# Two temporaries for the post-norm, and cross-attention of the prompt in two blocks of 256 tokens

### What is the reference?

```python
def cross_attn(h, mem_k, mem_v, w_xq, w_xo):        # 4 heads of 256 channels
    q = (h @ w_xq).reshape(B, L, XA_HEADS, XA_DH)
    s = jnp.einsum('blhd,bmhd->bhlm', q, mem_k).astype(jnp.float32) * (XA_DH ** -0.5)
    p = jax.nn.softmax(s, axis=-1).astype(h.dtype)
    o = jnp.einsum('bhlm,bmhd->blhd', p, mem_v).reshape(B, L, D_MODEL)
    return o @ w_xo

def layer(...):
    m, s_gla_new, s_ret_new = mixer_block(rmsnorm(x, g_pre_mix), ...)
    x = x + rmsnorm(m, g_post_mix)
    x = x + rmsnorm(cross_attn(rmsnorm(x, g_pre_xa), mem_k, mem_v, w_xq, w_xo), g_post_xa)
    hf = rmsnorm(x, g_pre_ffn)
    x = x + rmsnorm(jnp.square(jax.nn.relu(hf @ w_up)) @ w_down, g_post_ffn)
```

### What was edited?

In the post-norm after the mixer and after the cross-attention the temporary alternates between two buffers (in the mixer, the second is a buffer of the mixer that is no longer used there). For the prompt groups the query projection is done in two blocks of 256 tokens, and the attention calls its helper for each head and each block; the exponentials and the reciprocals of the two blocks lie in the two halves of the same tensors, with a buffer of the scheduler for each half. The sample group keeps its blocks.

```diff
-                    t1x_ap = t1x.t
+                    t1y = TB(BS[1]["gg"].t[:, 0:4, :].rearrange("p t d -> p (t d)"), "t1y")
+                    t1y.b = BS[1]["gg"].b
...
-                    post_norm_add(p, "g_post_mix", i, xs.bl[i], t1x)
+                    post_norm_add(p, "g_post_mix", i, xs.bl[i], t1x if i % 2 == 0 else t1y)
...
+                tmpx2 = sb([128, D], F32, stack=ph)
...
-                for (c0, n) in nblocks:
+                for (c0, n) in (nblocks if has_s else [(0, 256), (256, 256)]):
                     for c in range(8):
                         p = ps()
                         feat_proj(sl, c * 128, h2T, c0, n, p)
...
-                def attend(segs, c0, n, KT_of, V_of, rdk):
-                    for h in range(4):
+                pTbufs = [Buf("pTb0"), Buf("pTb1")]
+                rbufs = [Buf("rec0"), Buf("rec1")]
+
+                def attend(segs, c0, n, KT_of, V_of, rdk, heads=(0, 1, 2, 3), pcol=0, blk=0):
+                    pb_ = pTbufs[blk]; rb_ = rbufs[blk]
+                    for h in heads:
...
-                        S.op("act", lambda e, psc=psc: e.activation(out=pTb.t[:, :, 0:n], in_=psc.t[:].rearrange("p (m t) -> p m t", m=2)[:, :, 0:n],
-                                                                      func=AF.Exp, scale=1.0 / 16.0), reads=[psc.b], writes=[pTb.b])
+                        S.op("act", lambda e, psc=psc: e.activation(out=pTb.t[:, :, pcol:pcol + n], in_=psc.t[:].rearrange("p (m t) -> p m t", m=2)[:, :, 0:n],
+                                                                      func=AF.Exp, scale=1.0 / 16.0), reads=[psc.b], writes=[pb_])
...
-                        S.op("dve", lambda e, pden=pden: e.reciprocal(out=rec.t[:, 0:n], in_=pden.t[:, 0:n]), reads=[pden.b], writes=[rec.b])
+                        S.op("dve", lambda e, pden=pden: e.reciprocal(out=rec.t[:, pcol:pcol + n], in_=pden.t[:, 0:n]), reads=[pden.b], writes=[rb_])
...
-                    attend([(0, 512)], 0, 512,
-                           lambda si, c, mc: KTp.t[:, c, mc * 128:(mc + 1) * 128],
-                           lambda si, mc, col: Vp.t[:, mc, col:col + 128], [KTp.b, Vp.b])
+                    for h_ in range(4):
+                        for blk_ in range(2):
+                            attend([(0, 256)], blk_ * 256, 256,
+                                   lambda si, c, mc: KTp.t[:, c, mc * 128:(mc + 1) * 128],
+                                   lambda si, mc, col: Vp.t[:, mc, col:col + 128], [KTp.b, Vp.b],
+                                   heads=(h_,), pcol=blk_ * 256, blk=blk_)
...
-                    post_norm_add(p, "g_post_xa", i, xs.bl[i], tmpx)
+                    post_norm_add(p, "g_post_xa", i, xs.bl[i], tmpx if i % 2 == 0 else tmpx2)
```

More of the change, by code:

```diff
@@ L936, in _build_body @@
                     t1x.b = gg.b
-                    t1x_ap = t1x.t
+                    t1y = TB(BS[1]["gg"].t[:, 0:4, :].rearrange("p t d -> p (t d)"), "t1y")
+                    t1y.b = BS[1]["gg"].b
                 else:
                     t1x = sb([128, D], F32, stack=ph)
-                    t1x_ap = t1x.t[:]
+                    t1y = t1x
                 if _os.environ.get("KDBG_SBUF"):
@@ L993, in attend @@
                                         out=pov.t[:, dc * 512 + so:dc * 512 + so + sw], lhsT=V_of(si, mc, h * 256 + dc * 128),
[L994 to L997, removed]
@@ L998, in attend @@
-                        S.op("dve", lambda e, pden=pden: e.reciprocal(out=rec.t[:, 0:n], in_=pden.t[:, 0:n]), reads=[pden.b], writes=[rec.b])
+                                        rhs=pTb.t[:, mc, pcol + so:pcol + so + sw], start=(mc == 0), stop=(mc == 1)))
+                        S.pe(fns, reads=rdk + [pb_], writes=[pov.b])
+                        S.pe([(lambda e, mc=mc: e.matmul(out=pden.t[:, 0:n], lhsT=onesb.t[:], rhs=pTb.t[:, mc, pcol:pcol + n], start=(mc == 0), stop=(mc == 1)))
+                              for mc in range(2)], reads=[onesb.b, pb_], writes=[pden.b])
@@ L999, in attend @@
+                        S.op("dve", lambda e, pden=pden: e.reciprocal(out=rec.t[:, pcol:pcol + n], in_=pden.t[:, 0:n]), reads=[pden.b], writes=[rb_])
                         for dc in range(2):
                             S.op("dve", lambda e, pov=pov, dc=dc, h=h: e.tensor_tensor(out=oxT.t[:, 2 * h + dc, c0:c0 + n], in0=pov.t[:, dc * 512:dc * 512 + n],
-                                                                                   in1=rec.t[:, 0:n], op=ALU.mult), reads=[pov.b, rec.b], writes=[oxT.b])
+                                                                                   in1=rec.t[:, pcol:pcol + n], op=ALU.mult), reads=[pov.b, rb_], writes=[oxT.b])
```

### What did one profiled run look like?

One profiled execution on the slowest core, in us unless ns is written; L12 is line 12 of the kernel. 1 busy time (PEld: TensorE's weight loads), 2 busy tenths in 40 slices (PEclk: granted clock), 3 DMA queues, 4 the chain that ended last, 5 costly groups with the idle time before them and its releaser, 6 DMA issues.

```text
span 3220.1 us, 33789 instructions; the slowest of 8 cores (3203.0 to 3220.1 us)
## 1 busy us (share of the span) xinstructions
PE 1893.0 (59%) x9688; PEld 1005.1 (31%) x9852; DVE 1408.0 (44%) x2811; ACT 896.2 (28%) x2168; POOL 152.7 (5%) x189
## 2 busy tenths in 40 slices
PE   1266665584666655836666558476665584555254
PEld 1133332231333322313333223133332232333242
DVE  1144543444444445444444454444444544554121
ACT  0133333212333332123433221233433211212120
POOL 0000000010000000100000001000000010000001
PEclk9677777797777777977777779777777797666666
DMA  6633333387333333973333338823334388999978
GB/s 119 131 59 50 56 54 53 51 131 164 58 51 51 50 61 53 131 164 49 53 50 53 66 53 129 166 44 56 57 58 70 53 119 177 208 230 217 162 120 123
DMA packets 200039, 305.63 MB, mean 95 GB/s; under 512 B 6401, under 2 KB 123425, under 8 KB 199858
## 3 DMA queue, kind: packets, MB, share of 16 engines
q0 software_dynamic: 151440, 230.86, 46.8%
q1 hardware_dynamic: 48418, 72.60, 7.2%
HBM read 505.46 MB, written 28.84 MB: 166 GB/s over the span
## 4 chain that ended last, share of the span: by engine, by line
PE 40%; DVE 19%; ACT 14%; DMA 12%; issue 12%; DVEq 1%; ACTq 1%; SPq 1%; POOL 0%; POOLq 0%
PE ps L46 40%; DVE t L46 19%; ACT t L46 14%; DMA t<-cmv 2%; DMA t<-sgla 2%; DMA t<-w_dn 1%; DMA t<-xp 1%; DMA oglas<-t 1%; DMA t<-w_up 1%; DVEq L189 1%; DMA t<-g_mem 1%; ACTq L189 1%; DMA omv<-t 1%; SPq L46 1%; DMA t<-c_ind_p 0%
## 5 line engine op out<-in xcount | busy, mean ns | idle before, releaser
L46 PE MATMUL ps<-t 128*128 128x512 bf16 (+9 forms) x9688 | 1893.0, 357 | 1316.5 <-DVE t L46 645.5
L46 PEld LDWEIGHTS ps<-t 128*128 128x128 bf16 (+3 forms) x9852 | 1005.1, 121 | 2203.5 <-issue 1663.3
L46 ACT ACTIVATE t<-ps 128x256 bf16<-128x256 f32 (+7 forms) x881 | 463.8, 527 | 1346.8 <-PE ps L46 1247.5
L46 ACT ACTIVATE t<-t 128x1 f32<-128x1 f32 (+4 forms) x1114 | 429.6, 400 | 910.8 <-DVE t L46 725.8
L46 DVE TENSOR_TENSOR t<-t 128x256 f32<-128x256 f32 (+5 forms) x839 | 390.3, 470 | 304.4 <-ACT t L46 248.9
L46 DVE SCALAR_TENSOR_TENSOR t<-ps,t 128x512 bf16<-128x512 f32 (+3 forms) x330 | 194.3, 589 | 443.1 <-ACT t L46 437.9
L46 DVE TENSOR_TENSOR t<-ps,t 128x128 bf16<-128x128 f32 (+6 forms) x489 | 241.7, 507 | 197.2 <-PE ps L46 147.9
L46 DVE SCALAR_TENSOR_TENSOR t<-t,ps 128x256 f32<-128x256 f32 x384 | 176.3, 478 | 89.9 <-ACT t L46 79.5
L46 DVE TENSOR_TENSOR t<-t,ps 128x1024 f32<-128x1024 f32 x119 | 145.3, 1221 | 120.0 <-PE ps L46 120.0
L46 DVE TENSOR_SCALAR t<-t 128x1 f32<-128x1 f32 (+1 forms) x293 | 76.4, 261 | 264.4 <-ACT t L46 256.8
L46 POOL DMA_DIRECT2D t<-w_inh x40 | 35.1, 878 | 1501.4 <-PE ps L46 1126.7
(11 more groups left out here) (14 smaller groups left out, 60.6 us busy)
## 6 DMA issues: line engine op xcount, KB each, us to landing
t<-w_inh POOLq DMA_DIRECT2D x20, 2560.0 KB, 21.0
t<-w_up POOLq DMA_DIRECT2D x40, 1024.0 KB, 12.3
t<-w_dn POOLq DMA_DIRECT2D x80, 512.0 KB, 15.0
t<-w_inh POOLq DMA_DIRECT2D x15, 2048.0 KB, 20.9
t<-w_inh POOLq DMA_DIRECT2D x5, 2080.0 KB, 16.2
t<-w_mo POOLq DMA_DIRECT2D x5, 2048.0 KB, 21.2
t<-w_xq POOLq DMA_DIRECT2D x5, 2048.0 KB, 17.1
t<-w_xo POOLq DMA_DIRECT2D x5, 2048.0 KB, 16.5
```

Of the source, the lines that this page charges most:

```text
L46: return getattr(engine, rec[0])(*rec[1], **rec[2])
```

### What were the times without the change?

| what | value |
|---|---|
| median of two runs | 3217.05 us |
| profiled execution, its own time | 3221.64 us |
| span of its slowest core (core 6) | 3220.1 us |
| TensorE busy with matmuls | 1893.0 us (59%) |
| VectorE busy | 1408.0 us (44%) |
| ScalarE busy | 896.2 us (28%) |
| chain that ended last | PE 40%, DVE 19%, ACT 14%, DMA 12%, issue 12% |

### What happened to the run time?

Run time stayed within half a per cent, up by 0.38%.

| | kernel before | changed kernel |
|---|---|---|
| median | 3220.31 us (10 runs) | 3233.72 us (11 runs) |
| ratio to the kernel before | 1 | 1.0038, 95% interval 1.0027 to 1.0049 |
| profiled execution, slowest core's span | 3220.1 us | 3232.9 us |

The change makes the kernel slower by 0.38%, about 12 us. In some runs of either kernel one half of the chip shows a lower TensorE clock and the time is some per cent longer; the medians are over all runs, the ratios leave these out.

What follows compares the result with a forecast made beforehand. The prediction took a loop between VectorE and TensorE to pace the prompt attention. Its stage grows by some 4 us, four times: 16 us, the rest nearly free, giving 3233 us, range 3216 to 3248 us.

Steps and rivals of the forecast that it cites:

- the turn-taking: Prompt attention: VectorE and TensorE alternate through a shared PSUM bank, eight times a group, 3.7 to 3.9 us a block.
- halved reciprocal: Prompt attention on VectorE: a reciprocal of 256 columns estimated at 1.75 us, against 3.36 us for the whole one.
- the hand-over: Prompt attention: VectorE's wait while the next sums' matmuls run after the multiplications leave the PSUM bank, 0.9 to 1.1 us.
- the forecast of 16 us: Prompt attention: each group's stage grows by some 4 us, four times.
- the earlier start and the smaller last block: Prompt attention: shorter fill before the first reciprocal and a smaller last block give back about 1.5 us a group.
- the split query projection: Prompt groups' query projection in 256-token blocks: costs TensorE nothing, judged from the memory-key projection's 0.87 us a block.
- the post-norm's second temporary: Post-norm: the second buffer buys nothing, because the first operation waits 0.76 us for ScalarE, not for its temporary.
- The counter-case: Prompt attention: hand-over fully hidden, VectorE without gaps at 2.8 us a block, about 3207 us; no separate chance given.

### Why was the prediction right?

**The main cause.** In the changed kernel the attention of the prompt groups took 123.5 us instead of 110.9 us, and with the attention alone put back to 512 tokens per call the kernel stood at 0.9998 of the time before (0.9987 to 1.0009). The split doubles two costs there: the part of a VectorE instruction that does not shrink with its columns, and the turns that VectorE and TensorE take. Before, they took turns once a head: the matmuls that form a head's row sums write a PSUM bank that the multiplications of the head before must first have read. The change made that eight turns a group instead of four. With separate banks, so that nobody waits for the other's turn, the split kernel fell to 0.9964 of the time before (0.9952 to 0.9977) and the unsplit one to 0.9951 (0.9936 to 0.9966). Between these two the attention differs by 5.3 us and not by 12.6 us, so about 7 us of the loss hang on the shared banks.

**The account of the 12.6 us.** From the rows of one core (core 6), added up over the four groups. Two rows of the kernel before, of the first and the last head of the first group:

```profile
563.25 3.36 DVE L46 RECIPROCAL t<-ps 128x512 f32<-128x512 f32 x1 [4.11 <-PE ps L46]
581.68 3.36 DVE L46 RECIPROCAL t<-ps 128x512 f32<-128x512 f32 x1 [0.91 <-PE ps L46]
```

- VectorE's run from a reciprocal's start to the last multiplication's end. A head is 6.28 - 1.33 = 4.95 us, two blocks are 2 x (3.65 - 0.83) = 5.64 us; 0.69 us for each of 16 heads is 11.0 us. Of this 7.6 us is busy time, the rest lies in the gaps of about 0.1 us between instructions. A reciprocal of half the columns takes 1.76 us, not half of 3.36, and a multiplication 0.42, not half of 0.69.
- The waits before the reciprocals behind the first. Before, 1.33 + 1.33 + 0.91 = 3.57 us in the first group and 3.86, 3.94 and 3.88 us in the others; after, 0.63 + 2 x 0.83 + 4 x 0.84 = 5.65 us in the first and nearly the same in the others: 7.4 us more in all. Some 5 us of this go with a lower TensorE clock in the changed kernel (an estimate, worked out in the last section).
- The wait before the first reciprocal of a group fell from 4.11 to 2.61 us, which gives 6.0 us back.

Together 12.4 us, against 12.7 us measured on this core and 12.6 us in the mean of the cores. The smaller first block does fill the stage sooner, as a split is meant to, but the fixed costs and the extra turns are three times as large.

**The forecast, point by point.** It said that the turn-taking stays and is done twice as often, at 3.7 to 3.9 us a block of 256 tokens; it is 3.65 us. The estimates of the halved reciprocal (1.75 us) and multiplications (0.95 us) were met to 0.01 us; the hand-over, VectorE's wait for the next row sums, was set at 0.9 to 1.1 us and measured 0.83. With eight of them instead of four of 1.33 us the forecast counted some 11 us for hand-overs over the four groups, where 7.4 us were measured, and that term is the main reason why the forecast of 16 us was some 3 us too large. It set 1.5 us a group for the earlier start and the smaller last block; the earlier start alone gave 1.5 us, and behind the last block nothing was gained (28.6 us before and 29.3 us after, in the four groups, from the last multiplication to the first operation of the post-norm). That the forecast time of 3233 us lies within 1 us of the measured 3233.72 us is luck: the 16 us were added to 3217.05 us, and the kernel before measured 3220.31 us over ten runs. It said that the split query projection costs TensorE nothing: it took 68.7 us against 69.4 in the four groups. It said that the post-norm's second temporary buys nothing, as the first operation waits for ScalarE: that wait is still there, 0.69 to 0.76 us, and together with the split query projection the temporaries made no difference in the run with the attention put back; alone they were not run. The counter-case, VectorE without gaps and a time near 3207 us, did not come from the change, since smaller blocks do not free the bank; it came only with separate banks: 2.73 us a block, and 0.9964 of the time before.

**What a fixed cost means here.** The multiplication at 512 and at 256 columns (0.688 and 0.425 us in the mean) leaves about 0.16 us that does not shrink, and the reciprocal (3.36 and 1.76 us) the same. The Trainium skill ("VectorE: DVE Perf Modes", the section on the TRN2 errata) gives an fp32 addition of N columns as (N+151)/0.96 ns, from which 0.157 us is an estimate of the part that does not shrink; the trace agrees with 0.16 us, for operations that read PSUM.

### What carries over to other kernels?

When two engines take turns through a buffer, splitting the work multiplies the turns and the fixed costs; here it gave back only the earlier start of the first piece. Look for the buffer that makes them take turns before making the pieces smaller. In a ring of buffers, count which earlier tile each new tile lands on: reassigning the eight banks was worth 0.5% here, where the split lost 0.4%. Before giving a temporary a second buffer, look in the trace whether its writer waits for its reader; here it waited for another engine, and no gain was seen.

### What did the runs show of the hardware that was not expected?

The split lowered TensorE's granted clock in the attention. Over the four groups it was 0.84, 0.71, 0.69 and 0.71 of full speed before, and 0.61, 0.64, 0.64 and 0.64 after (core 6). The other cores show 0.61 to 0.64 after as well, against 0.69 to 0.84 before, and with the attention alone put back to 512 tokens it was 0.69 to 0.84 again. In the changed kernel six matmuls of 256 columns took 0.82 us early in the first group's attention (granted clock 1.00) and 1.44 us after two blocks of short batches with idle times between (granted clock 0.50): the step from 2.4 to 1.2 GHz. VectorE's wait was 0.63 us behind the fast batch and 0.84 us behind the slow ones. Had the 0.63 us held for all, six waits a group would have been 0.2 us shorter, some 5 us over the four groups; that is worked out from these rows, and no run isolated it.

The split query projection took twice the matmuls at 256 columns without more time: eight of them came every 0.87 us (a cast on VectorE for every second one, 0.42 + 1.32 = 1.74 us); that is half the time of eight at 512 columns, 1.73 us.
